# Storing each unit of weights as 16 shares of 64 KB and loading it in two transfers

### What does this kernel compute?

```python
xn = rms_norm(h_res, attn_norm_w[l])
proj = einsum('bsd,de->bse', xn, w_in[l])      # q, k, v, gate_b, gate_c, hc
attn = diff_attention(rope(rms_norm(q)), rope(rms_norm(k)), v, lam)
attn = rms_norm(attn, subln_w[l], SUBLN_EPS) * (1.0 - lam_init)
conv = gate_b * causal_depthwise_conv(gate_c * hc, conv_w[l])
h_res = h_res + einsum('bse,ed->bsd', concat([attn, conv]), w_out[l])
fn = rms_norm(h_res, ffn_norm_w[l])
h_res = h_res + einsum('bsf,fd->bsd', silu(fn @ w_gate[l]) * (fn @ w_up[l]), w_down[l])
```

### Which lines change?

In HBM a unit is stored as [16, 2, 8, 1024]: 16 shares of 8 rows each, and in a share the 8 rows of the first block and then the 8 rows of the second, 64 KB in all. Each whole unit is loaded by two transfers of 512 KB, one for each block, and both raise the place's semaphore, so that consumers wait for twice the count. The first two units and the last one are loaded in the same parts as before, from the new layout.

```diff
+SHARES = 16
@@ landed
-        return s_raw[PLACE[u]], 16 * TURN[u]
+        return s_raw[PLACE[u]], 2 * 16 * TURN[u]
@@ sync
+            def rows_of(name, g):
+                if name[0] in "TVX":
+                    whole, m = {"T": x_turned, "V": w_v, "X": x_rows}[name[0]], int(name[1:])
+                else:
+                    b, m = name[1:].split(".")
+                    m = int(m) + (CT // UK if name[0] == "O" else 0)
+                    whole = w_in[WIN[name[0]] + int(b)] if name[0] in WIN else SOURCE[name[0]][int(b)]
+                return whole[m, :, g, :, :]
@@ load
-                        sp.dma_start(dst[:, c], src[kk // 2][:, part]).then_inc(s_last[kk], 16)
-                else:
-                    sp.dma_start(dst.rearrange("p (g c) -> p g c", g=2), src.rearrange("g p c -> p g c")).then_inc(s_raw[n], 16)
+                        sp.dma_start(dst[:, c], rows_of(name, kk // 2)[:, :, part]).then_inc(s_last[kk], 16)
+                else:
+                    for g in range(2):
+                        half = slice(g * UNIT // 2, (g + 1) * UNIT // 2)
+                        sp.dma_start(dst[:, half], rows_of(name, g)).then_inc(s_raw[n], 16)
@@ in_halves
-    a = a.reshape(a.shape[:-1] + (2, a.shape[-1] // 2))
+    a = a.reshape(a.shape[:-2] + (SHARES, P // SHARES, 2, a.shape[-1] // 2))
     return np.ascontiguousarray(np.moveaxis(a, -2, -3))
```

More of the change, by code:

```diff
@@ L509, in load @@
                 dst = w_raw[n][:, :]
[L510 to L517, removed]
-                else:
-                    b, m = name[1:].split(".")
-                    src = SOURCE[name[0]][int(b)][int(m) + (CT // UK if name[0] == "O" else 0)]
                 if name == LAST:
@@ L523, in load @@
                         c, part = slice(kk * NB, (kk + 1) * NB), slice(kk % 2 * NB, (kk % 2 + 1) * NB)
-                        sp.dma_start(dst[:, c], src[kk // 2][:, part]).then_inc(s_last[kk], 16)
+                        sp.dma_start(dst[:, c], rows_of(name, kk // 2)[:, :, part]).then_inc(s_last[kk], 16)
                 else:
-                    sp.dma_start(dst.rearrange("p (g c) -> p g c", g=2), src.rearrange("g p c -> p g c")).then_inc(s_raw[n], 16)
+                    for g in range(2):
+                        half = slice(g * UNIT // 2, (g + 1) * UNIT // 2)
+                        sp.dma_start(dst[:, half], rows_of(name, g)).then_inc(s_raw[n], 16)
             t0, k0 = w_raw[place("T0")], w_raw[place("K0.0")]
-            x0, w0 = x_turned[0], w_in[WIN["K"]][0]
             for kk in range(2):
                 c = slice(kk * NB, (kk + 1) * NB)
[L532 to L535, removed]
+                sp.dma_start(t0[:, c], rows_of("T0", 0)[:, :, c]).then_inc(s_first[2 * kk], 16)
+                sp.dma_start(k0[:, c], rows_of("K0.0", 0)[:, :, c]).then_inc(s_first[2 * kk + 1], 16)
+            sp.dma_start(t0[:, 2 * SEQ:4 * SEQ], rows_of("T0", 1)).then_inc(s_first[4], 16)
+            sp.dma_start(k0[:, 2 * NB:4 * NB], rows_of("K0.0", 1)).then_inc(s_first[5], 16)
             for u in range(2, UNITS):
```

### Where does the old version spend its time?

The page is one execution under the profiler, slowest core; times in us unless marked ns, Lnnn a source line. Parts: engine busy times, 40 slices in busy tenths (PEclk is TensorE's granted clock), DMA queues, the critical chain, the costliest instruction groups (busy, mean ns, idle before and its releaser), DMA issues.

```text
span 672.2 us, 7480 instructions; the slowest of 8 cores (667.7 to 672.2 us)
## 1 busy us (share of the span) xinstructions
PE 539.3 (80%) x2606; PEld 246.7 (37%) x2606; DVE 155.2 (23%) x268; ACT 130.3 (19%) x231; POOL 20.7 (3%) x31
## 2 busy tenths in 40 slices
PE   3999999999999999799998676665656666567675
PEld 2875677532357668233332122211112121112121
DVE  3697664735121110321111001001001000000000
ACT  5582343222122122222111011001001000000000
POOL 0100100200102000000000000000000000000000
PEclk9999999999999999799999899899999999998889
DMA  8999999999999999999999999999999999999996
GB/s 225 285 330 317 328 332 311 306 324 328 328 332 335 321 331 334 319 334 338 321 328 338 325 330 341 327 317 341 332 324 337 329 332 337 325 330 312 319 327 213
DMA packets 56900, 215.77 MB, mean 321 GB/s; under 512 B 3488, under 2 KB 3616, under 8 KB 56864
## 3 DMA queue, kind: packets, MB, share of 16 engines
q1 hardware_dynamic: 56720, 215.23, 97.6%
q10 hardware_dynamic: 144, 0.07, 0.1%
HBM read 214.76 MB, written 0.52 MB: 320 GB/s over the span
## 4 chain that ended last, share of the span: by engine, by line
DMA 41%; PE 37%; SPq 17%; issue 2%; DVE 2%; ACT 1%; DVEq 0%; ACTq 0%
DMA w_raw<-in_w_down 21%; SPq L526 16%; PE bank L1354 14%; DMA w_raw<-in_w_gate 10%; PE bank L1176 9%; DMA w_raw<-in_w_up 6%; DMA w_raw<-in_w_in 4%; PE bank L1437 2%; PE bank L1452 2%; PE bank L1381 2%; PE bank L1438 2%; PE bank L1439 2%; PE bank L1259 1%; PE bank L1320 1%; PE bank L1236 0%
## 5 line engine op out<-in xcount | busy, mean ns | idle before, releaser
L1354 PE MATMUL bank<-w_raw,fn 128*64 128x512 f32 x704 | 167.7, 612 | 59.7 <-DMA w_raw<-in_w_up 33.0
L1354 PE MATMUL bank<-w_raw,hid 128*64 128x512 f32 x344 | 87.7, 632 | 47.9 <-DMA w_raw<-in_w_down 47.8
L1354 PEld LDWEIGHTS bank<-w_raw,fn 128*64 128x64 f32 x704 | 51.7, 139 | 167.1 <-issue 166.8
L651 ACT ACTIVATE bottom<-bank 64x512 f32<-64x512 f32 x37 | 22.0, 594 | 319.6 <-PE bank L1354 319.6
L1354 PEld LDWEIGHTS bank<-w_raw,hid 128*64 128x64 f32 x344 | 25.8, 142 | 109.0 <-issue 108.9
L1176 PE MATMUL bank<-wh,xh 128*128 128x512 f32 x128 | 51.2, 409 | 12.4 <-ACT wh L618 10.6
L1354 PE MATMUL bank<-w_raw,own 128*64 128x512 f32 x256 | 59.3, 600 | 0.0
L1176 PE MATMUL bank<-w_lo,xh 128*128 128x512 f32 x128 | 49.7, 397 | 0.0
L1176 PE MATMUL bank<-wh,w_lo 128*128 128x512 f32 x128 | 49.1, 391 | 0.0
L889 DVE TENSOR_TENSOR u_nat<-bank,bottom 64x512 f32<-64x512 f32 x11 | 7.5, 683 | 108.5 <-ACT bottom L651 108.5
L1176 PEld LDWEIGHTS bank<-wh,xh 128*128 128x128 f32 x128 | 24.3, 192 | 21.3 <-issue 16.6
(11 more groups left out here) (155 smaller groups left out, 387.1 us busy)
## 6 DMA issues: line engine op xcount, KB each, us to landing
w_raw<-in_w_gate SPq DMA_DIRECT2D x44, 1024.0 KB, 23.0
w_raw<-in_w_up SPq DMA_DIRECT2D x44, 1024.0 KB, 22.5
w_raw<-in_w_down SPq DMA_DIRECT2D x43, 1024.0 KB, 12.6
w_raw<-in_w_in SPq DMA_DIRECT2D x39, 1024.0 KB, 17.7
w_raw<-in_w_out SPq DMA_DIRECT2D x16, 1024.0 KB, 21.0
w_raw<-in_w_v SPq DMA_DIRECT2D x8, 1024.0 KB, 22.4
w_raw<-in_x_rows SPq DMA_DIRECT2D x4, 1024.0 KB, 22.1
w_raw<-in_x_turned SPq DMA_DIRECT2D x3, 1024.0 KB, 20.8
```

Source lines behind the costliest of these rows:

```text
L651: act.activation(bottom[:, n % 2, :], bank[OWN:P, BANK[b], :], ACT.Copy).then_inc(s_bottom, 1)
L1354: ins = pe.matmul(bank[rows, BANK[b], :], operand[:, skip + k, 0:OWN], w[:, kk * NB:(kk + 1) * NB], start=k < 2 and (first if k == 0 else ...
```

### How long did it take before?

| | |
|---|---|
| time, median of 3 | 677.15 us |
| the profiled execution's own time | 673.74 us |
| its span, slowest core | 672.2 us (all cores 667.7 to 672.2) |
| TensorE busy | 539.3 us (80%) |
| VectorE, ScalarE busy | 155.2 us (23%), 130.3 us (19%) |
| read from HBM | 214.76 MB, 320 GB/s over the span |
| queue of the loads | 97.6% of 16 DMA engines' span |
| chain that ended last | DMA 41%, PE 37%, SPq 17% |

### Faster or slower?

Run time went up by 22.7%.

| | before | after |
|---|---|---|
| time | 676.82 us (median of 4) | 833.59 us (median of 4, 826.66 to 848.87) |
| the profiled execution's own time | 673.74 us | 826.66 us |
| span of each core | 667.7 to 672.2 us | 703.1 to 825.1 us |

The kernel is slower by a ratio of 1.2274, with an interval of 1.2166 to 1.2383. The predicted time was 676 us with a range up to 687 us.

The account below looks back on a forecast made before the run. The prediction took the kernel to be bound by its input stream for nearly its whole length. It summed 677.15 + 2 (completions) - 3 (order of addresses) to about 676 us, with a range of 667 to 687 us.

Parts of the forecast that it names:

- What remains is the order of addresses.: Whole-unit loads: one engine reads one contiguous run instead of alternating 4 KB pieces 512 KB apart; the only remaining effect.
- The addresses themselves: 1% either way, leaning to 3 us better.: Transfer rate of the input stream: 1% better to 1% worse of 320 GB/s, leaning better; 0.5% of 650 us, 3 us.
- Twice as many completions: 2 us.: DMA engines: 201 x 16 more completion packets; at 10 ns each per engine, 201 x 10 ns = 2 us.
- The prediction's rival: DMA engines: each completion holds an engine until its 32 KB lands, 201 x 50 ns, 687 us; slower by over 0.2%: 0.35.
- More issues, off the path.: SyncE: 201 added issues x 0.367 us, about 74 us, off the path; two take 0.73 of a unit's 3.1 us.
- TensorE off the path in most of the kernel.: TensorE sets pace only from about 60 to 300 us; busy only 55 us of 90 in a late stage.

### Why was the prediction wrong?

The kernel was predicted at 676 us, with nearly all change coming from the order of addresses in HBM. It took 833.59 us (median of 4); the ratio is 1.2274 (1.2166 to 1.2383), about 154 us.

**The main cause.** The source of a transfer is now described as 16 shares of 8 rows, where it was 128 rows, and with it the 16 DMA engines take longer over nearly every packet. The mean 4 KB packet went from 197.8 to 237.8 ns over all cores, and to 254.7 ns on the slowest, where an engine's 3,240 packets of 4 KB, the pieces in which it moves the weights, then fill the 825 us span. With 32 shares of 4 rows, and all else as in the changed kernel, the time was 677.53 us against 677.72 us before it. With the blocks of a unit left apart but a gap behind every 8 rows, so that the source is again 16 shares of 8, it was 856.14 us, where the kernel before took 668.8 us on the same chip.

**How it slows them.** The runs show that what matters is how a transfer's rows are grouped. Splitting a unit by partitions, 64 rows in each transfer, from the untouched layout, took 914.43 us. In all three slow kernels nearly all packets lie between 159 ns and about twice that (99% points of 305 to 332 ns), and waits of over 700 ns have nearly vanished: 39 of 414,720 packets in the changed kernel, 4,869 in the one before. That is what two engines sharing one way into SBUF would show: 159 ns when one is alone, 318 ns when both are there. Most packets lie between the two (median 238 ns), so the engines would meet for part of a packet's time. It would also explain why the cores differ by 122 us in one execution (703.1 to 825.1 us): two engines that happen to get out of step hinder each other less. Core 5 moved 306 GB/s from 250 to 350 us and 339 GB/s from 450 to 550 us with loads of the same shape. The trace does not name the engine or the rows of a packet, so the sharing itself is inferred from these durations and not seen.

The Trainium skill (DMA: Bandwidth & Descriptors, The descriptor swizzle) states that a transfer to 128 partitions gives an engine 4 rows and the 4 rows 32 further on, and SBUF — State Buffer (Door 1: The DMA port swizzle) that those 8 rows share one of 16 ports. The kernel before agrees, as far as durations tell: 128 rows at one pitch, four packets in five at 159 ns. Shares of 4 rows can be dealt that way too, which fits their 677.53 us, but no trace here shows the dealing. If a share of 8 rows goes whole to one engine, then by that port table of the Trainium skill engines 0 and 4, 1 and 5, and so on write through the same two ports, which fits the 166 to 330 ns of 98.8% of the packets. By the same section of the Trainium skill, 64 partitions reach only 8 ports; the kernel that loads 64 partitions at a time agrees in direction, at 244 GB/s instead of 320, and how far its two transfers overlapped was not measured.

**"What remains is the order of addresses."** This is the step that failed. The prediction compared bytes, packet sizes, counts and addresses. It even said that one engine would now read one contiguous run, which is another sharing out of the rows, but it priced this on the side of HBM alone, at up to 1%. It did not ask which rows of SBUF that engine would then write, and no term stood for engines hindering each other there. What it left at nothing was worth about 154 us (0.2274 x 676.8). That the new description of the source costs this time is shown by the kernels with 4 rows in a share and with a gap behind every 8; that the place is SBUF is inferred, from the packets and from the loss that two transfers to 64 partitions bring with the layout in HBM untouched.

**The addresses themselves: 1% either way, leaning to 3 us better.** With whole rows of 8 KB, where each transfer reads 4 KB of every 8 KB, the ratio was 1.019, so addresses can matter somewhat more than 1%. That loss sat on four of the eight cores, which got 160 to 177 GB/s in the first 20 us instead of about 240. With shares of 4 rows the ratio was 0.9987, with an interval that includes 1: no gain is shown. The order of the changed kernel itself, every other 32 KB, was not timed apart from its shares of 8 rows.

**Twice as many completions: 2 us.** This held. With the old layout in two transfers the ratio was 1.0025 (1.0007 to 1.0043), about 1.7 us. The prediction's rival, by which each completion costs 50 ns and the kernel takes 687 us, named the right direction by a wrong mechanism, and its time was far too small.

**More issues, off the path.** The conclusion held, but not the price: two issues were taken as 0.73 us of SyncE, and they took at least 2 x 536 ns = 1.07 us. The kernel with shares of 4 rows pays 534 ns as well and loses nothing, since its median issue (1.14 us) waits for room in the queue anyway.

**TensorE off the path in most of the kernel.** This held also after the change: TensorE's share of the chain that ended last fell from 37% to 11%. Its granted clock was 0.81 from 450 to 550 us on the slowest core, but it was busy for only 61 us of 100. In the old layout with two transfers a core at a clock of 0.86 from 250 to 350 us still received 333 GB/s.

### What carries over to other kernels?

A layout in HBM is also a choice of how the transfer is described, and these runs point to that description deciding which engine handles which rows of SBUF. When all engines are busy and the rate is low, look at the durations of packets of one size: a floor that is gone, with nearly all packets between one and two times that floor, points to engines in each other's way, while most at the floor with a few very long ones is what the kernels that read 317 to 322 GB/s show here. When rows are regrouped, time more than one group size: 8 rows cost 23% here, 4 nothing. Keep each transfer on all 128 partitions: halves of 64 gave 244 GB/s.

### What was not expected of the hardware?

- Grouping the rows of the source by 8 costs 23%, grouping them by 4 nothing (833.59 and 677.53 us), at the same number of packets and of bytes.
- Two transfers to 64 partitions each cost more than anything else tried: 914.43 us (885.14 to 954.47), although together they write the same rows.
- An issue of 512 KB takes at least 327 ns from 128 rows at one pitch, and 534 to 536 ns from shares of either size, more than the 367 ns of one of 1 MB.
- A completion packet took 9.0 ns on average in the kernel before and in the three kernels that kept its rate (672.45, 681.47 and 677.53 us) and 13.5 ns on average in the changed one.
